# One diffusion step with expert retrieval: where the exponentials, the key scores, the picks and the gate stores stand among the row tiles

**Trace summary.** How to read it: one execution, slowest core, us unless ns; L and a number is a source line. 1 busy time by engine, 2 the same in 40 slices (tenths; PEclk the granted TensorE clock), 3 DMA queues, 4 the chain that set the end, 5 groups by cost and what they waited for, 6 DMA issues and landing times.

```text
span 3241.0 us, 52910 instructions
## 1 busy us (share of the span) xinstructions
PE 2972.8 (92%) x15772; PEld 2656.9 (82%) x15772; DVE 2021.6 (62%) x3633; ACT 1216.8 (38%) x1642; POOL 672.6 (21%) x293
## 2 busy tenths in 40 slices
PE   5878899999998989999998989999998989999997
PEld 2736898898998978888878889899898888888885
DVE  2334367777887745555555547898888855555554
ACT  2224333233555423333333333333454433333333
POOL 0300044444443310000000004555433330000000
PEclk8869999999999999999999999999999999999998
DMA  6522576675677777677753334455477676777773
GB/s 204 152 67 78 149 200 185 179 210 158 168 176 193 175 211 225 226 223 224 226 185 91 110 100 148 147 154 158 125 179 185 168 196 215 224 226 226 224 224 116
DMA packets 623576, 569.56 MB, mean 176 GB/s; under 512 B 243432, under 2 KB 587780, under 8 KB 623492
## 3 DMA queue, kind: packets, MB, share of 16 engines
q1 hardware_dynamic: 623204, 568.43, 60.2%
q10 hardware_dynamic: 288, 0.13, 0.0%
HBM read 466.05 MB, written 102.37 MB: 175 GB/s over the span
## 4 chain that ended last, share of the span: by engine, by line
issue 67%; PE 18%; POOL 11%; DMA 1%; SPq 1%; ACT 1%; DVE 0%; POOLq 0%; DVEq 0%; ACTq 0%
PE PS L1204 16%; POOL ULO L632 10%; DMA MODR<-in_mod_w_dram 1%; POOL AR L619 0%; PE PS L1004 0%; POOLq L629 0%; PE PS L943 0%; SPq L415 0%; DMA RAW<-in_a_out_w_dram 0%; PE PS L959 0%; PE PS L1029 0%; PE PS L1031 0%; PE PS L1030 0%; POOL AR L624 0%; POOL AR L626 0%
## 5 line engine op out<-in xcount | busy, mean ns | idle before, releaser
L632 POOL TENSOR_TENSOR ULO<-UT,UHI 128x1024 fp32r<-128x1024 f32 x256 | 642.6, 2511 | 1867.5 <-ACT UHI L833 1867.5
L1178 PE MATMUL PS<-HH,UHI 128*128 128x384 f32 x2048 | 715.6, 349 | 54.7 <-POOL ULO L632 54.7
L1516 DVE STREAM_TRANSPOSE UT<-URAW 128x1024 f32<-128x1024 f32 x256 | 558.8, 2184 | 294.9 <-DMA URAW<-in_peer_u_dram 140.6
L1179 PE MATMUL PS<-HL,UHI 128*128 128x384 f32 x2048 | 698.7, 341 | 0.0
L1180 PE MATMUL PS<-HH,ULO 128*128 128x384 f32 x2048 | 698.5, 341 | 0.0
L833 ACT ACTIVATE UHI<-UT 128x1024 fp32r<-128x1024 f32 x256 | 271.0, 1059 | 802.6 <-PE PS L1180 636.3
L1351 DVE TENSOR_TENSOR WLO<-RAW,WHI 128x1024 fp32r<-128x1024 f32 x322 | 394.5, 1225 | 243.4 <-ACT WHI L719 241.9
L1204 PE MATMUL PS<-WHI,EHI 128*128 128x512 f32 x1536 | 473.2, 389 | 2.2 <-DVE WLO L1351 2.2
L1204 PE MATMUL PS<-WLO,EHI 128*128 128x512 f32 x1536 | 472.8, 389 | 0.0
L1204 PE MATMUL PS<-WHI,ELO 128*128 128x512 f32 x1536 | 472.8, 389 | 0.0
L1178 PEld LDWEIGHTS PS<-HH,UHI 128*128 128x128 f32 x2048 | 396.9, 194 | 72.7 <-issue 72.5
(11 more groups left out here) (184 smaller groups left out, 2892.2 us busy)
## 6 DMA issues: line engine op xcount, KB each, us to landing
URAW<-in_peer_u_dram SPq DMA_DIRECT2D x1024, 128.0 KB, 2.8
RAW<-in_peer_v_dram SPq DMA_DIRECT2D x256, 512.0 KB, 3.6
MODR<-in_mod_w_dram SPq DMA_DIRECT2D x48, 1024.0 KB, 6.8
gelu_dram<-GEL SPq DMA_DIRECT2D x256, 192.0 KB, 2.2
gates_dram<-AR SPq DMA_DIRECT2D x48, 1024.0 KB, 6.7
GIN<-gates_dram SPq DMA_DIRECT2D x256, 192.0 KB, 2.4
SIN_<-gelu_dram SPq DMA_DIRECT2D x256, 192.0 KB, 2.5
RAW<-in_peer_wq_dram SPq DMA_DIRECT2D x32, 512.0 KB, 4.1
```

The costliest lines, as they stand in the source:

```text
L632: pool.tensor_tensor(ULO[k][:, :], UT[:, k, :], UHI[k][:, :].bitcast(F32), ALU.subtract).then_inc(s_ulo, 1)
L1178: nc.tensor.matmul(PS[:, k, 0:T], UHI[k][:, cols], HH[:, c_, :], start=c_ == 0, stop=False)
L1179: nc.tensor.matmul(PS[:, k, 0:T], UHI[k][:, cols], HL[:, c_, :], start=False, stop=False)
L1516: V.transpose(UT[:, k, :].rearrange("p (c b e) -> p c b e", c=KC, b=4), URAW[:, k, :, :].rearrange("p b (j c) -> p c b j", c=KC)).then_inc ...
```

**Old kernel.**

| | us |
|---|---|
| median of 3 runs | 3246.4 |
| lowest and highest | 3243.23 and 3250.98 |
| the profiled execution | 3243.13 |
| its span, first to last instruction | 3241.0 |
| PE busy | 2972.8 (92%) |
| VectorE busy | 2021.6 (62%) |
| ACT busy | 1216.8 (38%) |
| POOL busy | 672.6 (21%) |

**Reference program.**

```python
def one(xb):                                   # 128 tokens
    q = (xb @ wq).reshape(PEER_BLOCK, PEER_HEADS, 2, PEER_DK)
    s = jnp.einsum("nhpk,pek->nhpe", q, subkeys)
    sv, si = lax.top_k(s, PEER_TOPK)
    cand = (sv[:, :, 0, :, None] + sv[:, :, 1, None, :]).reshape(PEER_BLOCK, PEER_HEADS, PEER_TOPK * PEER_TOPK)
    fv, fi = lax.top_k(cand, PEER_TOPK)
    i1 = jnp.take_along_axis(si[:, :, 0], fi // PEER_TOPK, axis=-1)
    i2 = jnp.take_along_axis(si[:, :, 1], fi % PEER_TOPK, axis=-1)
    idx = i1 * PEER_NKEYS + i2
    g = jax.nn.softmax(fv.astype(jnp.float32), axis=-1).astype(xb.dtype)
    act = jax.nn.gelu(jnp.einsum("nhed,nd->nhe", U[idx], xb), approximate=False)
    return jnp.einsum("nhe,nhed->nd", g * act, V[idx])
```

**Modification.**

`S_LEVEL1` and `S_LEVEL2` become 18 and 6, so that the scores of the next token tile are computed behind the 18th row tile. The exponential and both table loads move from behind the 24th row tile to behind the 18th, ahead of the copy of these scores. The turning of the picks and their copy move behind the sixth row tile of the next selection (`S_PICK`); those of the third token tile stay behind row tile 71. VectorE's program is not changed. In layer 0 the loops over six row tiles are written out, with the modulation rows at the same row tiles as before. A half of the gates is stored in eight pieces of 512 KB instead of four of 1024: six at steps 2 to 7 and two at the first two steps of the half after. ACT's wait for a stage now stands inside the loop, behind the first row tile's gelu, with a semaphore for each stage. The last half keeps its four pieces (`QUARTERS`).

```diff
-S_LEVEL1, S_LEVEL2 = 12, 12
+S_LEVEL1, S_LEVEL2 = 18, 6
+S_PICK = 6
-PIECES = 4
+PIECES = 8
+QUARTERS = 4
@@ SP
-                        ins.then_inc(s_gst, 16)
+                        ins.then_inc(s_gst[half % 2], 16)
                         s_step(l)(i, k)
                 for half in range(HALVES):
-                    s_tiles(sp, at, 2, s_step(l))
+                    if half >= 2:
+                        s_tiles(sp, at, 2, store_step(half - 2, at - 6))
+                    else:
+                        s_tiles(sp, at, 2, s_step(l))
                     if half:
                         sp.wait_ge(s_gev, 4 + 16 * (HALVES * l + half))
-                        s_tiles(sp, at + 2, PIECES, store_step(half - 1, at + 2))
+                        s_tiles(sp, at + 2, 6, store_step(half - 1, at + 2))
...
-                    s_tiles(sp, at + 6, 2, s_step(l))
                     at += 2 * TURNS
-                s_tiles(sp, at, 2, s_step(l))
+                s_tiles(sp, at, 2, store_step(HALVES - 2, at - 6))
@@ ACT
+                def picks_out(tile):
+                    act.wait_ge(s_ptr, TT * l + tile + 1)
+                    cols = slice(tile * P, tile * P + P)
+                    nc.scalar.activation(PICK[:, :, cols], PS[:, 7, 0:3 * P].rearrange("p (a b) -> p a b", a=3), ACT.Copy)\
+                        .then_inc(s_pte, 1)
                 for tile in range(TT):
                     g = TT * l + tile
-                    s_steps_beside(at, S_LEVEL1)
+                    s_steps_beside(at, S_PICK)
+                    if tile:
+                        picks_out(tile - 1)
+                    s_steps_beside(at + S_PICK, S_LEVEL1 - S_PICK)
                     at += S_LEVEL1
+                    act.wait_ge(s_d, g + 1)
+                    nc.scalar.activation(EX[:, :, :], EX[:, :, :], ACT.Exp).then_inc(s_e, 1)
+                    gelu_table()
                     if tile + 1 < TT:
                         copy_scores(tile + 1)
                     s_steps_beside(at, S_LEVEL2)
                     at += S_LEVEL2
-                    act.wait_ge(s_d, g + 1)
-                    nc.scalar.activation(EX[:, :, :], EX[:, :, :], ACT.Exp).then_inc(s_e, 1)
-                    gelu_table()
-                    act.wait_ge(s_ptr, g + 1)
...
+                picks_out(TT - 1)
                 for half in range(HALVES):
-                    if half >= 2:
-                        act.wait_ge(s_gst, 16 * PIECES * ((HALVES - 1) * l + half - 1))
                     with act.Fori(0, TURNS) as i:
                         for k in range(2):
                             s_step(at // 2 + i, k)
+                            if half >= 2 and k == 0:
+                                act.wait_ge(s_gst[half % 2], 16 * PIECES * ((HALVES - half % 2) // 2 * l + half // 2))
@@ PE
                 for tile in range(TT):
-                    s_tiles_beside(at, S_LEVEL1)
+                    s_tiles_beside(at, S_PICK)
+                    if tile:
+                        turn_picks(tile - 1)
+                    s_tiles_beside(at + S_PICK, S_LEVEL1 - S_PICK)
                     at += S_LEVEL1
                     if tile + 1 < TT:
                         tile_scores(tile + 1)
                     s_tiles_beside(at, S_LEVEL2)
                     at += S_LEVEL2
-                    turn_picks(tile)
+                turn_picks(TT - 1)
```

More of the change, by code:

```diff
@@ L294, in build_step @@
         s_gev = sem("s_gev")
-        s_gst = sem("s_gst")
-        s_glast = [sem(f"s_glast{i}") for i in range(PIECES)]
+        s_gst = [sem(f"s_gst{i}") for i in range(2)]
+        s_glast = [sem(f"s_glast{i}") for i in range(QUARTERS)]
         u_in = [sem(f"u_in{i}") for i in range(2)]
@@ L560, in _ @@
                     s_step(l)((at + 2 + q) // 2, q % 2)
-                at += 2 + PIECES
+                at += 2 + QUARTERS
                 assert at == P - 2
-                sp.wait_ge(s_gst, 16 * PIECES * (HALVES - 1) * (l + 1))
+                for k in range(2):
+                    sp.wait_ge(s_gst[k], 16 * PIECES * ((HALVES - k) // 2) * (l + 1))
                 sp.wait_ge(s_glast[0], 16 * (l + 1))
@@ L581, in v_loads @@
                             load_v(l, t, k)
-                quarter = P // PIECES // 2
+                quarter = P // QUARTERS // 2
                 v_loads(1, quarter)
-                for q in range(1, PIECES):
+                for q in range(1, QUARTERS):
                     sp.wait_ge(s_glast[q], 16 * (l + 1))
@@ L860, in s_steps_beside @@
                     if l == 0:
-                        r = first // 12
-                        with act.Fori(0, 2) as i:
+                        for six in range(first // 6, (first + count) // 6):
+                            r, i = divmod(six, 2)
                             for j in range(6):
-                                s_step(6 * r + 3 * i + j // 2, j % 2)
+                                s_step(3 * six + j // 2, j % 2)
                                 if j % 3 == 0:
                                     next_mod(r, i, j // 3)
-                        next_mod_row(r)
+                            if i:
+                                next_mod_row(r)
                     else:
                         s_tiles(act, first, count, s_step)
+                def picks_out(tile):
[3 more added lines that the diff above has]
+                        .then_inc(s_pte, 1)
                 for tile in range(TT):
                     g = TT * l + tile
-                    s_steps_beside(at, S_LEVEL1)
+                    s_steps_beside(at, S_PICK)
+                    if tile:
+                        picks_out(tile - 1)
+                    s_steps_beside(at + S_PICK, S_LEVEL1 - S_PICK)
                     at += S_LEVEL1
+                    act.wait_ge(s_d, g + 1)
+                    nc.scalar.activation(EX[:, :, :], EX[:, :, :], ACT.Exp).then_inc(s_e, 1)
+                    gelu_table()
                     if tile + 1 < TT:
@@ L1213, in s_tiles_beside @@
                     if l == 0:
-                        r = first // 12
-                        with pe.Fori(0, 2) as i:
+                        for six in range(first // 6, (first + count) // 6):
+                            r, i = divmod(six, 2)
                             for j in range(6):
-                                s_tile(6 * r + 3 * i + j // 2, j % 2)
+                                s_tile(3 * six + j // 2, j % 2)
                                 if j % 3 == 0:
                                     next_mod(r, i, j // 3)
-                        next_mod_row(r)
+                            if i:
+                                next_mod_row(r)
                     else:
```

9 lines of the change are left out of this document (3 added, 6 removed).

**Effect.** Faster: a run takes 3.4% less time than it did.

The changed kernel takes 3136.7 us in the median of four runs (3132.0 to 3141.7), the kernel before 3245.3, here also in four (3243.2 to 3251.0): a ratio of 0.9663, with a 95% interval of 0.9642 to 0.9684, 108.6 us less. The forecast was 3143. The profiled execution took 3139.2 us, its span 3137.0, 104.0 less than the span before, where the sum had said 102.8.

The account below looks back on a forecast made before the run. TensorE was taken to set the pace (4.16 us per row tile) wherever nothing makes it wait. Gains of 15.2 + 9.7 + 18.1 + 59.8 = 102.8 us took the median from 3246.4 to 3143 us, range 3120 to 3175.

Parts of the forecast that it names:

- Exponentials and picks, layer 1: Layer 1's selection: 12.3 us of PE waits and 3 x 2.2 of clock removed, 3.7 paid back, net 15.2 us.
- ACT's block behind step 18: ACT in the selection: 6.5 us with the scores' copy, next conversion wanted at 7.7, so cover 1.2 us.
- the new wait at the first gate products: Head of each layer's gate stage: PE waits 2.9 us (2.4 in layer 0), plus 0.8 of clock in layer 1.
- Scores at the 18th: Both selections: scores fill PE's wait for ULO at the 21st tile; 18.1 us in all, 9.2 in layer 1.
- the new dates: Layer 1's selection: with scores ahead, tile 68's turn is wanted at 2277.6; further turns come 0 to 0.7 us late.
- the clock term: Layer 0's selection: scores leaving the place behind the modulation row escape half clock, gaining 2 x 1.7 = 3.4 us.
- Stores: Gate stages of both layers: the 66.8 us stall goes, less 4 for odd late loads; net 59.8 us after 3 lost.
- the end of a layer: Last two pieces of the fifth half, at steps 120 and 121, cost 1.5 us per layer, 3 in all.
- Rival (a): Gate stage: stores still hold the loads, DMA busy 83% of every tile; half the gain, 3173 us, chance 0.13.
- (b): Selection: VectorE stays the bound or ACT's cover is not enough; 43 becomes 15, 3171 us, chance 0.13.
- (c): Gate stores: price goes by number, not size, 80 pieces costing 134 us; kernel 27 slower, 3273 us, chance 0.04.
- (d): Whole kernel: all waits go, with the clock; residues of 4, 3, 4.5 and 3 us vanish, 3128 us, chance 0.08.

Follow-up runs that it names:

- both steps: Changed kernel; in layer 1 ACT copies the third picks ahead of its step for row tile 71 and awaits the first one-hots before the gate loop: 3131.3 us.
- its control: The changed kernel itself, unchanged, run once more on the same chip as a yardstick: 3135.7 us.
- the selection alone: The changed kernel with the stores of the kernel before, four pieces of 1 MB at steps 2 to 5: 3209.9 us.
- both placements of the stores: Changed kernel with 512 KB stores paired at steps 2 to 5, 3202.4 us; with 1 MB stores at every second step, 3135.7 us.
- the two runs on the gate head: Changed kernel, layer 1: third picks copied ahead of ACT's step for tile 71, 3135.3 us; ACT also awaiting the first one-hots, 3131.3 us.

**Why the prediction was right, point by point.**

**The sum** was 102.8 and is 104.0 in the spans, but by terms that cancel: layer 0's selection 13.3 (forecast 18.6), layer 1's 20.7 (24.4), stores 65.7 (59.8), the stretch between the layers 4.6 (0), the remainder -0.2. That the sum came within 1.2 us is luck: 9.0 us too much in the selection and 10.5 too little elsewhere, and layer 0's term alone varies by 9 us from execution to execution.

**Exponentials and picks, layer 1: right in what it removes.** The 12.3 us of waiting and the slow clock behind them are gone, and turning the picks behind the sixth tile costs 0.25 us (that tile takes 4.41 instead of 4.16) and 0.1 on the tile behind it, less than the 0.55 I took. With the scores, a whole selection was to gain 6.3 + 4.6 = 10.9 us; the second one gained 11.06. ACT's block behind step 18 fits with 1.39 us to spare, where I had 1.2:

```profile
2000.16 1.06 ACT L838 ACTIVATE UHI<-UT 128x1024 fp32r<-128x1024 f32 x1 [1.39 <-PE PS L1192]
```

**The step that failed** is the new wait at the first gate products: 2.9 us and 0.8 of clock, measured 6.46 and 1.7 (3.78 for products that take 2.05). I took the three durations from the earlier trace rows, where POOL was idle beside them; in the changed order the same instructions meet POOL's ULO twice, at 1.2 and 2.2 us. That is 4.5 us, the whole of layer 1's shortfall of 3.7 less small gains, and the shortfall lies in that stretch: row tiles 48 to 73 were to gain 4.8 us (4.1, twice 2.2 of clock, less 3.7) and gained 1.2. The price could be read ahead: in the gate stages of the kernel before, seven scaled one-hots took 2.5 us beside POOL's ULO. The run with both steps shows it by removing it: 5.8 us at the place. In layer 0 I had 2.4 and there was no such wait, since S of tile 72 runs at half clock behind a modulation row (8.42 us with its products) and so covers it.

**Scores at the 18th: right, in layer 1 to a few tenths.** Three tiles behind the scores are late by 0.1 to 0.3 us each, 0.6 in sum, as the new dates said, and the third selection kept its stall. In layer 0 PE's waits for ULO behind the first tile fell from 17.7 us to 13.6, and to 8.8 in the second execution.

**Layer 0: the mean holds, the clock term does not.** This selection varies much. The same code stands in seven of the profiled kernels (the changed one, its control, the selection alone, both placements of the stores, and the two runs on the gate head) and takes 390.8 to 400.1 us for 73 row tiles, 394.4 in the mean; the old order takes 411.5 and, with the new stores, 417.9. Against the mean of these two that is a gain of about 20, where I had 18.6, and the 13.3 of the first profile is a draw from it. So the term is confirmed only to within its scatter. But the 3.4 us that the scores should gain by leaving the place behind the modulation row did not come. The window over the S tile that now stands there, in the changed kernel:

```profile
458.67:465.58 6.91, 6.91 (x41) 0.75 0.94 253
```

The half clock is still there and now slows this S tile: 6.91 us where it took 5.37 behind the scores. The S tile ahead with its modulation row, this S tile, and the scores at their new place are 7.82 + 6.91 + 3.49 = 18.2 us; before, with the scores in between, 13.02 + 5.37 = 18.4. Over the two places of this kind and the seven executions the S tile takes 6.96 us in the mean, 5.37 in two of the fourteen and 6.6 to 8.0 in the others, so the gain is 0.1 us a place and not 1.7. The slow clock follows the modulation row (sixteen products of two columns in 3.8 us), and moving what stands behind it changes who pays. I had argued this for the exponentials (3.8 instead of 6.6) and then forgotten it for the scores.

**Stores: the mechanism right, 6 us too careful.** Each of the two reductions was not needed: of 66.8 us 64.3 came back (4 allowed for late loads, measured 2.5), and the end of a layer, where I had a cost of 3 us, gained 1.4 (tiles 120 to 127: 40.46 to 39.29 and 39.67 to 39.49). SP is held 3.1 us behind a piece, 1.3 more than without, as 512 KB of DMA at 2.1 less the 0.8 that have passed when the loads come. Rival (a), with DMA busy for 77 to 79% of the gate stage, did not come: no wait for a load is left.

**The rivals.** (a), (b) and (c) did not come, as the runs above show. Of (d) part came: the residue in the gate stage and the cost at the end are nearly gone, the waits in the selection are not.

**Open**: the 4.6 us between the layers. The runs give 797.0 to 800.5 us there, after 801.9 in the one profile of the kernel before, without an order that follows an edit.

**What to carry to other kernels.**

When transfers hold up loads, count what is asked for in consecutive steps, not the pieces: here 1 MB at every second step was as good as 512 KB at each, and 512 KB in pairs as bad as 1 MB in a row. When a step moves, a duration from the old place holds only if the same neighbours run beside it: look at each new neighbour on POOL before a short VectorE operation is priced. Here a slow stretch of the clock belonged to what stood ahead of it, and moving the work behind it handed the price to the next.

**What the runs showed of the hardware that I had not expected.**

A VectorE comparison of 128 x 1024 that takes 1.23 us took 2.42 and a scaled one-hot of 0.34 took 2.49 while POOL's ULO (2.40 us) ran; the other way round POOL took 2.84. Transposes of 128 x 1024 in the changed kernel took 2.03 to 2.33 us beside the same POOL instruction (median 2.23) and 1.99 to 2.19 without it (median 2.16). In the kernel before such collisions make seven of PE's waits in the gate stages 3.9 to 4.1 us long, and they come and go with the late loads that shift VectorE. Two issues of 512 KB in a row hold SP's queue for 1.76 us, and the next four loads for 4.17.
